# SSD norm sums as split fp32r products, and retention's sample products in two parts

### What does this kernel compute?

```python
def mixer_layer(x, ...):
    h = rmsnorm(x, norm_w)
    z, xbc, dt_raw, q, k, v, g_ret, u, g_pool = split_cols(h @ w_in, IN_SIZES)
    ...
    y, h_new = ssd_chunked(xs, dt, a, bm, cm, h0)
    y = y + xs * d_skip
    y = y * silu(z)                              # 2 groups of 512 columns
    y_ssd = rmsnorm(y, ssd_norm_w)               # a norm over each group
    o, s_new = retention_chunked(qr, kr, vr, ret_s)   # y = scores @ v + (q @ s) * decay
    ...
    mix = concat([y_ssd, y_ret, y_pool])
    return x + mix @ w_out, ...
```

### What does the change do?

The squares' sums of each SSD group are split in a high and a low fp32r part, by a ScalarE copy and a VectorE subtraction, and their sum over partitions is two fp32r matmuls with rounded ones, where it was one fp32 matmul. Both groups' sums stand in unit `S_NORM + 3` after its third step; before, they stood in and behind `S_NORM + 2`. The scaling of y starts a unit later and takes three units (3, 3 and 2 chunks), where it took four of two. `ret_inter` is issued in two parts of 64 matmuls, after the third and the tenth step of its unit, where it was one block after the eighth.

```diff
+Y_AT = {0: (0, 1, 2), 1: (3, 4, 5), 2: (6, 7)}
...
+        sq_hi = [place(f"branch_square_high_{g}", [P, TOK], F32R, at=xbc_at + 4 * (TOK + SMP) * (8 + g))[:, :]
+                 for g in range(GROUPS)]
+        sq_lo = [place(f"branch_square_low_{g}", [P, TOK], F32R, at=(halo_at, cvt_at)[g])[:, :] for g in range(GROUPS)]
...
+        ones_r = place("ones_rounded", [P, P], F32R, at=vtok_at)
...
-            def project(u, between=None, at=KT - 1):
+            def project(u, between=None, at=KT - 1, then=None, then_at=KT):
...
                             between()
+                        if half * KT + k == then_at and then is not None:
+                            then()
...
-            def ret_inter():
+            def ret_inter(part):
 
                 pe.wait_ge(*of(r0_in, 16))
-                for n in range(NB):
+                for n in range(STRIPS * part, STRIPS * (part + 1)):
...
-                mm.then_inc(rs_I, 1)
+                if part:
+                    mm.then_inc(rs_I, 1)
...
             def ssd_norm_sum(g):
 
-                pe.wait_ge(*of(b_add, 4 * (g + 1)))
+                pe.wait_ge(*of(b_lo, g + 1))
                 pe.wait_ge(*of(b_ln, RP))
                 for half in range(2):
-                    mm = pe.matmul(mb[:, 2 * g + half, 0:HALF], ones, halves(z_gate[g])[:, half, :],
-                                   start=True, stop=True)
+                    out = mb[:, 2 * g + half, 0:HALF]
+                    pe.matmul(out, ones_r[:, :], halves(sq_hi[g])[:, half, :], start=True, stop=False)
+                    mm = pe.matmul(out, ones_r[:, :], halves(sq_lo[g])[:, half, :], start=False, stop=True)
                 mm.then_inc(b_sum, 1)
...
                     if u == S_RST:
-                        project(u, ret_inter)
+                        project(u, lambda: ret_inter(0), 2, lambda: ret_inter(1), KT + 1)
...
-                    elif u == S_NORM + 2:
-                        project(u, lambda: ssd_norm_sum(0))
-                        ssd_norm_sum(1)
+                    elif u == S_NORM + 3:
+                        project(u, lambda: (ssd_norm_sum(0), ssd_norm_sum(1)), 2)
...
                             go(act(tmp[:, j % 2, :], xbc[:, j, :], ACT.Square), b_sq, RP + j + 1)
-                    if u == S_NORM + GROUPS:
+                        eng.wait_ge(*of(b_add, 4 * g + 4))
+                        go(act(sq_hi[g], z_gate[g], ACT.Copy), b_hi, g + 1)
+                    if u == S_NORM + GROUPS + 1:
                         eng.preload_act_table_set("natural_log_exp_and_others")
                         two_rstd(RP, PAIRS // GROUPS * P)
-                    if S_NORM + GROUPS < u < S_NORM + GROUPS + 5:
-                        for j in (2 * (u - S_NORM - GROUPS - 1), 2 * (u - S_NORM - GROUPS - 1) + 1):
-                            split_y(j)
+                    for j in Y_AT.get(u - S_NORM - GROUPS - 2, ()):
+                        split_y(j)
...
+                        if g == 0:
+                            go(V.tensor_copy(ones_r[:, :], ones))
+                        eng.wait_ge(*of(b_hi, g + 1))
+                        settle()
+                        go(V.tensor_tensor(sq_lo[g], z_gate[g], sq_hi[g].bitcast(F32), ALU.subtract), b_lo, g + 1)
+                    for j in Y_AT.get(u - S_NORM - GROUPS - 1, ()):
+                        y = xbc[:, j, :]
+                        eng.wait_ge(*of(b_rstd, RP + j // 4 + 1))
+                        go(V.scalar_tensor_tensor(out=y, in0=y, scalar=v_(V_SN + j), in1=rstds[j // 4],
+                                                  op0=ALU.mult, op1=ALU.mult), y_full, j + 1)
+                    for j in Y_AT.get(u - S_NORM - GROUPS - 2, ()):
+                        eng.wait_ge(*of(y_hi, j + 1))
+                        go(V.tensor_tensor(hin[:, 1, j, :], xbc[:, j, :], hin[:, 0, j, :].bitcast(F32),
+                                           ALU.subtract), y_lo, j + 1)
```

More of the change, by code:

```diff
@@ L179, in trunk @@
         rS = place("ret_state", [P, RP, P], at=rw + 4 * 4096)
+        xbc_at = top[0]
         xbc_two = place("xbc", [P, CONV_CHUNKS, TOK + SMP])
@@ L185, in trunk @@
         vT = place("vT", [P, RP, TOK])
+        halo_at = top[0]
         halo = place("halo", [P, 2, PHALO])
+        cvt_at = top[0]
         cvt = place("conv_out", [P, 2, PHALO])
@@ L351, in trunk @@
         b_sq = sem("branch_squared", RP + PAIRS)
+        b_hi = sem("branch_squares_high", GROUPS)
+        b_lo = sem("branch_squares_split", GROUPS)
         b_add = sem("branch_squares_added", PAIRS)
```

### What does the profiler show before the change?

One profiled execution on the slowest core, in us unless ns is written; L12 is line 12 of the kernel. 1 busy time (PEld: TensorE's weight loads), 2 busy tenths in 40 slices (PEclk: granted clock), 3 DMA queues, 4 the chain that ended last, 5 costly groups with the idle time before them and its releaser, 6 DMA issues.

```text
span 956.7 us, 18777 instructions
## 1 busy us (share of the span) xinstructions
PE 945.1 (99%) x7942; PEld 898.9 (94%) x7942; DVE 679.9 (71%) x927; ACT 423.7 (44%) x710; POOL 43.5 (5%) x148
## 2 busy tenths in 40 slices
PE   8999999999999999999999999999999999999996
PEld 7899999999989889999999999999989988999996
DVE  6787778666995568664557877777679747786544
ACT  6432553235774145532334225532267632554243
POOL 0000101010010000000000001101101000000000
PEclk9999999899999999999999999998999999999999
DMA  7334222134234463323432442122433452562222
GB/s 277 105 116 140 69 66 67 51 111 155 91 106 158 152 223 127 131 91 111 132 128 66 135 143 67 46 67 53 159 105 101 138 200 66 221 209 67 76 80 100
DMA packets 38421, 112.56 MB, mean 118 GB/s; under 512 B 11104, under 2 KB 14048, under 8 KB 36928
## 3 DMA queue, kind: packets, MB, share of 16 engines
q1 hardware_dynamic: 38080, 110.46, 35.2%
q0 software_dynamic: 256, 0.88, 0.3%
HBM read 93.85 MB, written 17.47 MB: 116 GB/s over the span
## 4 chain that ended last, share of the span: by engine, by line
PE 90%; DVE 4%; ACT 4%; DMA 1%; issue 1%; SPq 0%; DVEq 0%; ACTq 0%
PE acc L554 26%; PE acc L556 25%; PE acc L555 25%; PE misc L690 1%; ACT decay L1033 1%; PE misc L676 1%; PE misc L743 1%; ACT w_hi L942 1%; PE misc L784 1%; PE misc L765 1%; DVE w_lo L1227 1%; PE acc L833 1%; PE misc L814 1%; ACT decay L1040 1%; PE misc L707 1%; DVE conv_out L1588 1%
## 5 line engine op out<-in xcount | busy, mean ns | idle before, releaser
L554 PE MATMUL acc<-hin,w_hi 128*128 128x288 f32 x1504 | 452.9, 301 | 0.3 <-DVE x L1673 0.3
L556 PE MATMUL acc<-hin,w_lo 128*128 128x288 f32 x1504 | 444.9, 296 | 0.0
L555 PE MATMUL acc<-hin,w_hi 128*128 128x288 f32 x1504 | 444.8, 296 | 0.0
L554 PEld LDWEIGHTS acc<-hin,w_hi 128*128 128x128 f32 x1504 | 284.2, 189 | 12.9 <-issue 11.3
L942 ACT ACTIVATE w_hi<-w_raw 128x1024 fp32r<-128x1024 f32 x119 | 125.8, 1057 | 379.9 <-PE acc L556 378.2
L555 PEld LDWEIGHTS acc<-hin,w_hi 128*128 128x128 f32 x1504 | 284.4, 189 | 0.4
L556 PEld LDWEIGHTS acc<-hin,w_lo 128*128 128x128 f32 x1504 | 284.1, 189 | 0.0
L1227 DVE TENSOR_TENSOR w_lo<-w_raw,w_hi 128x1024 fp32r<-128x1024 f32 x119 | 145.4, 1222 | 135.2 <-ACT w_hi L942 134.9
L554 PE MATMUL acc<-mix,w_hi 128*128 128x288 f32 x416 | 124.3, 299 | 1.3 <-DVE mix L1233 0.9
L556 PE MATMUL acc<-mix,w_lo 128*128 128x288 f32 x416 | 122.6, 295 | 0.0
L555 PE MATMUL acc<-mix,w_hi 128*128 128x288 f32 x416 | 122.5, 294 | 0.0
(11 more groups left out here) (218 smaller groups left out, 1052.6 us busy)
## 6 DMA issues: line engine op xcount, KB each, us to landing
w_raw<-in_w SPq DMA_DIRECT2D x119, 512.0 KB, 3.7
decay<-cum_rows SPq DMA_DIRECT2D x8, 1024.0 KB, 6.2
h<-in_ssm SPq DMA_DIRECT2D x16, 512.0 KB, 6.7
out_ssm_s<-h SPq DMA_DIRECT2D x16, 512.0 KB, 6.0
x<-in_x SPq DMA_DIRECT2D x8, 576.0 KB, 6.3
x_kept<-x SPq DMA_DIRECT2D x4, 576.0 KB, 2.8
x<-x_kept SPq DMA_DIRECT2D x4, 576.0 KB, 5.8
out_y<-x SPq DMA_DIRECT2D x8, 288.0 KB, 2.3
```

The lines of the kernel that those rows point to most:

```text
L554: pe.matmul(out, wh, hi, start=k == 0, stop=False)
L555: pe.matmul(out, wh, lo, start=False, stop=False)
L556: return pe.matmul(out, wl, hi, start=False, stop=k == KT - 1)
```

### What were the times without the change?

| what | value |
|---|---|
| time, median of 3 runs | 954.91 us (954.11 to 955.33) |
| profiled execution: its time, its span | 958.53 us, 956.7 us |
| TensorE matmul (PE) busy | 945.1 us, 99% of the span |
| VectorE (DVE) busy | 679.9 us, 71% |
| ScalarE (ACT) busy | 423.7 us, 44% |
| mean granted TensorE clock | 0.992 |
| chain that ended last, share of PE | 90% |

### What did the forecast say?

TensorE was taken to set the time, 99% busy, only its own work and clock counting. Split -6.4, norm's sums -1.8 and new wait +1.4 gave -6.8 us, so 948.1 us, range 946.0 to 952.0.

### What happened to the run time?

About level: a run takes 0.34% less time than it did.

The changed kernel takes 952.88 us (median of 11 executions, 952.61 to 953.56); the kernel before, run beside it, takes 954.91 us (11 executions, 953.82 to 958.44). The ratio is 0.9966 [0.9954, 0.9979]: faster by a third of a per cent, or 2.0 us of the medians, where 6.8 us were forecast.

The account below looks back on a forecast made before the run.

Parts of the forecast that it names:

- 6.8 us at half clock: Behind retention's sample products: clock falls about three us into the 4.43 us block, back by 190 us; half of it lost.
- 3.4 us won per layer: Retention's sample products: split in two parts of 64 with 21 projection matmuls between, no clock fall expected; two layers 6.8 us less.
- another switch between matmul kinds: Split of retention's sample products: one more switch in each layer, costing perhaps 0.4 us over two layers.
- The 1.6: Retention's sample products: each part of 64 takes about 1.6 us, from 41 small matmuls passing per us at full clock.
- An fp32 product of 288 columns: Norm's sums: 0.485 us against two fp32r products at 0.133 each; 0.44 us less per group, 1.8 us for four groups.
- the new wait: Norm's second group: low part ready near 396.5 us, TensorE asks near 395.8; 0.7 us idle per layer, 1.4 in all.
- The denser scaling of y: VectorE's y scaling: denser, but has slack before the output units need it; no time added to the sum.

### Why was the prediction wrong: the base of its sum?

The forecast was 948.1 us, faster with a chance of 0.88; the kernel is faster, at 952.88 us, 0.9 us above the range's end.

**The main cause of the outcome.** One block of 128 small matmuls lets TensorE's granted clock fall from 1.00 to 0.50 (2.4 to 1.2 GHz), though TensorE is busy throughout. Split in two parts with 21 projection matmuls between, no fall is seen: with the split alone the kernel took 953.16 us with mean clocks of 0.997 to 0.999 in twelve executions; with the whole block put back into the changed kernel it took 953.53 to 958.13 us with 0.990 to 0.996. Neither the earlier place (whole block there: 953.53 to 959.09 us) nor two short parts with 3 projection matmuls between (954.1 to 958.68 us) keeps the clock up.

**The step that failed: taking the profiled fall for the fall of every execution.** The forecast read 6.8 us at half clock per layer, twice, from the profile of before, and took the gain off the median of 954.91 us. But that profiled execution took 958.53 us, 3.6 us above the median, and this was printed beside its span. Over 52 executions the kernel before took 953.80 to 959.28 us at mean clocks from 0.997 down to 0.990, and a second profile of the same program, at 953.93 us, shows a short fall in one layer and none in the other. The stretch from retention's last block of outputs to the first sums of the sample states takes 17.37, 15.88 or 14.35 us, so a layer's fall costs 3.0, 1.5 or 0 us. Without any fall, the kernel before would take 953.93 - 1.5 = 952.4 us, an estimate from that second profile. Its median therefore held about 954.91 - 952.4 = 2.5 us that the split could win, not 6. The estimate closes: 952.4 + 2 x 0.29 for the split's own cost - 0.15 for the norm is 952.8 us, against 952.88 measured.

The forecast was 4.8 us too low. About 3.6 of this is the base: between the two traces the split and the norm's part save 5.6 us, between the medians 2.0. The other 1.2 are the sizes of terms, below. The 2.0 rests on a median that itself moves: over the 52 executions the kernel before has 955.68 us, and the changed kernel is 2.8 us below that.

The Trainium skill, page "TensorE: Matmul & The Clock Gate", section on the clock gate ("What's actually happening"), says that the hardware's watch over TensorE's activity runs freely, without starting anew with a kernel, so that the point of a clock change differs between runs of one kernel. The spread of 0.990 to 0.997 over 52 executions of one program agrees with that; no run here shows the watch itself.

**The size of the fall, where it happens.** The forecast had 3.4 us won per layer, less 0.2 for another switch between matmul kinds. Where the clock fell fully, the stretch cost 17.37 us against 14.64 after: 2.73 us. Two terms were off. First, 6.8 us at half clock were counted as half lost, but a projection matmul takes 0.24 us there and 0.13 at full clock, so some 45% is lost; the block, at half clock for about 1.4 us of its 4.43, lost 0.6 (it takes 3.83 without the fall). Together the fall cost 17.37 - 14.35 = 3.0 us. Second, each part takes 1.97 us, not 1.6, and the split costs 0.29 us, not 0.2. The 1.6 came from 41 small matmuls counted in one microsecond, and that count takes in those which only reach into it; the pace is 128 in 3.83 us, or 33 per us.

**The norm.** An fp32 product of 288 columns at 0.485 us against two fp32r ones at 0.133 each was read correctly, which gives 0.88 us less per layer. So was the new wait: 0.7 us per layer was forecast, and from start to start TensorE loses 0.69 (the 0.5 us listed as its wait counts only from the end of the matmul before). What was left out is that the matmul after the first one behind the wait starts 0.24 us later, where 0.13 is the pace: 0.11 us more. The sum, 0.88 - 0.69 - 0.11 = 0.08, is what was measured: the norm's part saved 0.07 and 0.08 us in its two layers, where 0.2 each were expected. Moving the sums six steps later, with no other change, took the kernel from 952.88 to 951.33 us. The denser scaling of y adds none to the list of TensorE's waits, as forecast.

**The direction.** Faster was right: each execution of before in the comparison, 953.82 us at best, is above the longest of the changed kernel, 953.56 us.

### What carries over to other kernels?

Before taking a gain from a profiled execution, hold its own time and mean clock against the median: if it lies above it by a good part of the gain, as here (3.6 of 6.8 us), the profile may show a worst case, and then the gain comes off the profile's time, not off the median. A run of small matmuls can lower TensorE's clock while its busy share stays at 99%, as here: look at the granted clock and at what a matmul takes on the chain, and try a stretch of large matmuls between the small ones (21 were enough here, 3 were not); whether it is long enough is read from the clocks of a dozen executions, not from one trace. Take a pace from a known number of instructions and their time, not from the count in a short window. And when a sum is moved behind a longer elementwise chain, place it where that chain has ended with some room: a wait listed as 0.5 us cost 0.83.

### What did the runs show of the hardware?

In the profiled executions the falls come in sizes: 0, 1.5 and 3.0 us per layer. The 52 times of the kernel before form four groups, near 953.9, 955.4, 956.9 and 958.4 us, which are 952.4 plus one to four times 1.5; that each group is a number of such falls is inferred from the times. No execution of the 52 was at 952.4 us, with no fall at all. Why at least one small fall came in each of them stays open, and so does what in the block of small matmuls lets the clock fall. It was also unexpected that the two parts with 0.6 us of large matmuls between them fall as often as the whole block, and that the fall can begin inside the block (4.43 us), inside the second part (3.23 us) or only behind it (3.83 us, then 0.24 us per matmul).
